# Complex products with real and imaginary part side by side, in the state-space tables of a two-layer trunk

**Profile.** One profiled execution on the slowest core, in us unless ns is written; L12 is line 12 of the kernel. 1 busy time (PEld: TensorE's weight loads), 2 busy tenths in 40 slices (PEclk: granted clock), 3 DMA queues, 4 the chain that ended last, 5 costly groups with the idle time before them and its releaser, 6 DMA issues.

```text
span 1116.0 us, 18771 instructions
## 1 busy us (share of the span) xinstructions
PE 1073.5 (96%) x7606; PEld 985.4 (88%) x7606; DVE 778.4 (70%) x893; ACT 590.0 (53%) x796; POOL 276.4 (25%) x285
## 2 busy tenths in 40 slices
PE   6899999959999999999999999999999899999997
PEld 6899999958999888888998888888988788888897
DVE  6678776877667777766687776676455677776676
ACT  6644435622236565655565555454577656565543
POOL 8799998970001100000220000011011110000021
PEclk9999999989999999999999999999999999999998
DMA  8455655522136556566555666656433455656552
GB/s 211 155 184 174 184 169 152 167 62 75 40 114 198 170 179 200 182 199 192 182 180 176 192 189 189 191 186 194 147 111 101 133 178 183 197 183 199 189 181 74
DMA packets 179675, 183.07 MB, mean 164 GB/s; under 512 B 16128, under 2 KB 173456, under 8 KB 179600
## 3 DMA queue, kind: packets, MB, share of 16 engines
q1 hardware_dynamic: 179456, 181.99, 52.7%
q10 hardware_dynamic: 144, 0.04, 0.0%
HBM read 180.95 MB, written 1.05 MB: 163 GB/s over the span
## 4 chain that ended last, share of the span: by engine, by line
PE 68%; POOL 18%; DVE 6%; ACT 4%; issue 3%; DMA 1%; POOLq 0%; SPq 0%; DVEq 0%; ACTq 0%
PE acc L1786 32%; PE acc L1788 16%; POOL tmp L514 7%; DVE w_lo L979 3%; POOL w_in_state L514 3%; POOL w_state_out L514 3%; POOL small L514 3%; PE bank L1464 2%; PE bank L1465 2%; PE bank L1466 2%; PE acc L1464 2%; PE acc L1465 2%; PE acc L1466 2%; ACT w_hi L643 1%; DVE op_both L992 1%
## 5 line engine op out<-in xcount | busy, mean ns | idle before, releaser
L979 DVE TENSOR_TENSOR w_lo<-raw,w_hi 128x1024 fp32r<-128x1024 f32 x346 | 449.7, 1309 | 203.9 <-ACT w_hi L643 202.5
L643 ACT ACTIVATE w_hi<-raw 128x1024 fp32r<-128x1024 f32 x346 | 356.9, 1040 | 230.9 <-PE acc L1788 89.9
L1786 PE MATMUL acc<-op_both,w_hi 128*128 128x512 f32 x1056 | 368.7, 393 | 1.2 <-DVE op_both L992 0.6
L1788 PE MATMUL acc<-op_both,w_lo 128*128 128x256 f32 x1056 | 295.8, 280 | 0.0
L1786 PEld LDWEIGHTS acc<-op_both,w_hi 128*128 128x128 f32 x1056 | 197.6, 187 | 46.0 <-issue 1.7
L1788 PEld LDWEIGHTS acc<-op_both,w_lo 128*128 128x128 f32 x1056 | 199.9, 189 | 0.0
L1464 PE MATMUL bank<-op_both,w_hi 128*128 128x256 f32 x576 | 170.5, 296 | 22.2 <-DVE op_both L992 13.8
L1786 PE MATMUL acc<-g_all,w_hi 128*128 128x512 f32 x528 | 183.2, 392 | 0.0
L1465 PE MATMUL bank<-op_both,w_lo 128*128 128x256 f32 x576 | 165.8, 288 | 0.0
L1466 PE MATMUL bank<-op_both,w_hi 128*128 128x256 f32 x576 | 165.7, 288 | 0.0
L468 POOL TENSOR_TENSOR square_sum<-squares 128x512 f32<-128x512 f32 x9 | 12.9, 1429 | 593.2 <-issue 591.9
(11 more groups left out here) (319 smaller groups left out, 1642.4 us busy)
## 6 DMA issues: line engine op xcount, KB each, us to landing
raw<-in_ffn_w_dram SPq DMA_DIRECT2D x258, 512.0 KB, 4.0
raw<-in_sb_w_qkv_dram SPq DMA_DIRECT2D x24, 512.0 KB, 3.9
raw<-in_s_w_glu_dram SPq DMA_DIRECT2D x16, 512.0 KB, 3.4
raw<-in_ple_gate_dram SPq DMA_DIRECT2D x16, 512.0 KB, 3.8
raw<-in_s_w_in_dram SPq DMA_DIRECT2D x8, 512.0 KB, 3.4
raw<-in_sb_w_o_dram SPq DMA_DIRECT2D x8, 512.0 KB, 3.4
raw<-in_ffn_w_dram SPq DMA_DIRECT2D x12, 256.0 KB, 3.2
raw<-in_ple_proj_dram SPq DMA_DIRECT2D x4, 512.0 KB, 3.6
```

The lines of the kernel that those rows point to most:

```text
L643: act.activation(w_hi[:, slot, 0:width], raw[:, slot, 0:width], ACT.Copy).then_inc(hi_done, 1)
L979: dve.tensor_tensor(w_lo[:, slot, 0:width], raw[:, slot, 0:width], w_hi[:, slot, 0:width].bitcast(F32), ALU.subtract).then_inc(lo_done, 1)
L1786: pe.matmul(pairs[h][:, m].rearrange("p i t -> p (i t)"), wh, x.rearrange("p i t -> p (i t)"), start=first, stop=False, skip_group_check=True)
L1788: return pe.matmul(pairs[h][:, m, 0, :], wl, x[:, 0, :], start=False, stop=last, skip_group_check=True)
```

**Old kernel.**

| what | value |
|---|---|
| median of three runs | 1120.37 us (1120.13 to 1124.22) |
| the profiled execution | 1117.72 us, span 1116.0 us |
| TensorE matmul busy | 1073.5 us (96%), 7606 matmuls |
| VectorE busy | 778.4 us (70%) |
| ScalarE busy | 590.0 us (53%) |
| GpSimd busy | 276.4 us (25%), 285 instructions |
| chain that ended last, GpSimd's share | 18% of the span |
| HBM read | 180.95 MB, 163 GB/s over the span |

**Computes.**

```python
for i in range(DEPTH):                      # DEPTH = 2
    h = h + 0.5 * swiglu(rmsnorm(h, ffn1_norm[i]), ffn1_w1[i], ffn1_w3[i], ffn1_w2[i])
    hn = rmsnorm(h, mix_norm[i])
    m = s5_mixer(hn, ...) if i % 2 == 0 else stick_breaking_mixer(hn, ...)
    h = h + m
    h = h + 0.5 * swiglu(rmsnorm(h, ffn2_norm[i]), ffn2_w1[i], ffn2_w3[i], ffn2_w2[i])
    gate = jax.nn.sigmoid(rmsnorm(h, ple_norm[i]) @ ple_gate[i])
    h = h + (p[i] @ ple_proj[i]) * gate
return rmsnorm(h, final_norm)
```

```python
dt = jnp.exp(log_dt)[:, None]
mag = jnp.exp(lam_re * dt)
abar_re, abar_im = mag * jnp.cos(lam_im * dt), mag * jnp.sin(lam_im * dt)
den = lam_re * lam_re + lam_im * lam_im
fr = ((abar_re - 1.0) * lam_re + abar_im * lam_im) / den
fi = (abar_im * lam_re - (abar_re - 1.0) * lam_im) / den
bbar_re = fr[..., None] * bre - fi[..., None] * bim
bbar_im = fr[..., None] * bim + fi[..., None] * bre
...   # s[t] = abar * s[t-1] + bbar u[t];  y = Re(c s)
```

**Modification.** A complex product took six operations: four real products, a difference and a sum. Where both parts of the left factor lie beside each other, both are now multiplied at once with the real and then with the imaginary part of the right factor, into two scratch tiles of twice the width; a difference and a sum follow as before, four operations in all. The weight tables (`joined`), the powers and the doublings of the phasors use this form; the last doubling keeps the six operations, and the square of the phasor behind it, which nothing reads, is left out. The tiles `turn_cos` and `turn_sin` become the two halves of one tile.

```diff
@@ -149,8 +149,8 @@
         w_in_state = sb("w_in_state", [P, 2, NQ, TAU, 2, H])
         w_state_out = sb("w_state_out", [P, 2, NQ, TAU + 1, 2, H])
         z_ops = sb("z_ops", [P, 2, NB, 4, T], F32R, at=spot["w_in_state"])
-        turn_cos = sb("turn_cos", [P, NQ, NC])
-        turn_sin = sb("turn_sin", [P, NQ, NC])
+        turn = sb("turn", [P, 2, NQ, NC])
+        turn_cos, turn_sin = turn[:, 0], turn[:, 1]
         decay = sb("decay", [P, NQ, NC])
         within = [sb(f"within{i}", [P, NQ // 2, P], at=half_1[1 - i]) for i in range(2)]
         x_scaled = sb("x_scaled", [P, KD, T], at=half_1[0])
@@ -544,13 +544,31 @@
                     tt(y, a_im, b_re)
                     tt(o_im, x, y, ALU.add)
 
+                def complex_product(o, a, b_re, b_im, xy):
+                    x, y = xy
+                    tt(x, a, b_re)
+                    tt(y, a, b_im)
+                    tt(o[:, 0], x[:, 0], y[:, 1], ALU.subtract)
+                    tt(o[:, 1], x[:, 1], y[:, 0], ALU.add)
+
+                def pair(i):
+                    return small[:, i:i + 2, :]
+
+                def scratch_of(n):
+                    return [tmp[:, i, 0:2 * n * NQ].rearrange("p (i j q) -> p i j q", i=2, j=n) for i in range(2)]
+
+                def scratch_pair():
+                    return [t[:, :, 0, :] for t in scratch_of(1)]
+
+                a_all = small[:, A:A + 8, :].rearrange("p (i j) q -> p i j q", i=2)
+                f_all = small[:, F:F + 8, :].rearrange("p (i j) q -> p i j q", i=2)
                 a_re = [None] + [sm(A + j) for j in range(4)]
                 a_im = [None] + [sm(A + 4 + j) for j in range(4)]
                 f_re, f_im = [sm(F + j) for j in range(4)], [sm(F + 4 + j) for j in range(4)]
-                wide = [tmp[:, i, 0:3 * NQ].rearrange("p (j q) -> p j q", j=3) for i in range(2)]
-
-                def alike(x, n):
-                    return x.unsqueeze(1).broadcast_to([P, n, NQ])
+
+                def alike(x, n=1):
+                    return x.unsqueeze(1).broadcast_to([P, 2, NQ]) if n == 1 else \
+                        x.unsqueeze(1).unsqueeze(1).broadcast_to([P, 2, n, NQ])
                 tt(a_re[1], sm(mag), sm(cos))
                 tt(a_im[1], sm(mag), sm(sin))
 
@@ -563,57 +581,53 @@
                 tt(sm(fi), sm(t0), sm(t1), ALU.subtract)
                 tt(f_re[0], sm(fr), sm(t2))
                 tt(f_im[0], sm(fi), sm(t2))
-                product(a_re[2], a_im[2], a_re[1], a_im[1], a_re[1], a_im[1], sm(t0), sm(t1))
-                product(small[:, A + 2:A + 4, :], small[:, A + 6:A + 8, :], small[:, A:A + 2, :], small[:, A + 4:A + 6, :],
-                        alike(a_re[2], 2), alike(a_im[2], 2), *(x[:, 0:2] for x in wide))
-                product(small[:, F + 1:F + 4, :], small[:, F + 5:F + 8, :], small[:, A:A + 3, :], small[:, A + 4:A + 7, :],
-                        alike(f_re[0], 3), alike(f_im[0], 3), *wide)
+                complex_product(a_all[:, :, 1, :], a_all[:, :, 0, :], alike(a_re[1]), alike(a_im[1]), scratch_pair())
+                complex_product(a_all[:, :, 2:4, :], a_all[:, :, 0:2, :], alike(a_re[2], 2), alike(a_im[2], 2), scratch_of(2))
+                complex_product(f_all[:, :, 1:4, :], a_all[:, :, 0:3, :], alike(f_re[0], 3), alike(f_im[0], 3), scratch_of(3))
 
                 def over(x, n):
                     return x.unsqueeze(2).broadcast_to([P, NQ, n])
-                xy = [tmp[:, i, 0:NQ * H].rearrange("p (q h) -> p q h", h=H) for i in range(2)]
-
-                def both(o, part, j, op):
-                    for e in range(2):
-                        r = slice(64 * e, 64 * e + 64)
-                        tt(o[r, part, :, j, e, :], xy[0][r], xy[1][r], op)
+
+                def over_both(x, n):
+                    return x.unsqueeze(1).unsqueeze(3).broadcast_to([P, 2, NQ, n])
+                xy = [tmp[:, i, 0:2 * NQ * H].rearrange("p (i q h) -> p i q h", i=2, h=H) for i in range(2)]
+
+                def joined(o, j, values, p_re, p_im, signs):
+                    tt(xy[0], values[:, :], over_both(p_re, H))
+                    tt(xy[1], values[:, :], over_both(p_im, H))
+                    for part, op in enumerate(signs):
+                        for e in range(2):
+                            r = slice(64 * e, 64 * e + 64)
+                            tt(o[r, part, :, j, e, :], xy[0][r, part], xy[1][r, 1 - part], op)
                 for tau in range(TAU):
-                    p_re, p_im = over(f_re[TAU - 1 - tau], H), over(f_im[TAU - 1 - tau], H)
-                    tt(xy[0], p_re, b_in[:, 0])
-                    tt(xy[1], p_im, b_in[:, 1])
-                    both(w_in_state, 0, tau, ALU.subtract)
-                    tt(xy[0], p_re, b_in[:, 1])
-                    tt(xy[1], p_im, b_in[:, 0])
-                    both(w_in_state, 1, tau, ALU.add)
+                    joined(w_in_state, tau, b_in, f_re[TAU - 1 - tau], f_im[TAU - 1 - tau], (ALU.subtract, ALU.add))
 
                 pool.wait_ge(state_zeroed, 4)
                 for j in range(1, TAU + 1):
                     if j == TAU:
                         pool.memset(within[0][:, :, :], 0.0).then_inc(weights_ready, 1)
-                    p_re, p_im = over(a_re[j], H), over(a_im[j], H)
-                    tt(xy[0], c_in[:, 0], p_re)
-                    tt(xy[1], c_in[:, 1], p_im)
-                    both(w_state_out, 0, j, ALU.add)
-                    tt(xy[0], c_in[:, 1], p_re)
-                    tt(xy[1], c_in[:, 0], p_im)
-                    both(w_state_out, 1, j, ALU.subtract)
+                    joined(w_state_out, j, c_in, a_re[j], a_im[j], (ALU.add, ALU.subtract))
                 pool.wait_ge(state_first, 4)
                 pool.memset(within[1][:, :, :], 0.0).then_inc(weights_ready, 1)
                 for _ in range(2):
                     tt(sm(mag), sm(mag), sm(mag))
 
-                e_re, e_im = sm(E), sm(E + 1)
-                product(e_re, e_im, sm(cos), sm(sin), sm(cos), sm(sin), sm(t0), sm(t1))
-                product(sm(fr), sm(fi), e_re, e_im, e_re, e_im, sm(t0), sm(t1))
-                link(pool.memset(turn_cos[:, :, 0:1], 1.0))
-                link(pool.memset(turn_sin[:, :, 0:1], 0.0))
-                n, cur, new = 1, (sm(fr), sm(fi)), (e_re, e_im)
-                while n < NC:
-                    xn = [tmp[:, i, 0:NQ * n].rearrange("p (q c) -> p q c", c=n) for i in range(2)]
-                    product(turn_cos[:, :, n:2 * n], turn_sin[:, :, n:2 * n], turn_cos[:, :, 0:n], turn_sin[:, :, 0:n],
-                            over(cur[0], n), over(cur[1], n), *xn)
-                    product(*new, *cur, *cur, sm(t0), sm(t1))
+                def times_itself(o, a):
+                    complex_product(pair(o), pair(a), alike(sm(a)), alike(sm(a + 1)), scratch_pair())
+                times_itself(E, cos)
+                times_itself(fr, E)
+                link(pool.memset(turn[:, 0, :, 0:1], 1.0))
+                link(pool.memset(turn[:, 1, :, 0:1], 0.0))
+                n, cur, new = 1, fr, E
+                while n < NC // 2:
+                    xn = [tmp[:, i, 0:2 * NQ * n].rearrange("p (i q c) -> p i q c", i=2, c=n) for i in range(2)]
+                    complex_product(turn[:, :, :, n:2 * n], turn[:, :, :, 0:n],
+                                    over_both(sm(cur), n), over_both(sm(cur + 1), n), xn)
+                    times_itself(new, cur)
                     cur, new, n = new, cur, 2 * n
+                xn = [tmp[:, i, 0:NQ * n].rearrange("p (q c) -> p q c", c=n) for i in range(2)]
+                product(turn_cos[:, :, n:2 * n], turn_sin[:, :, n:2 * n], turn_cos[:, :, 0:n], turn_sin[:, :, 0:n],
+                        over(sm(cur), n), over(sm(cur + 1), n), *xn)
                 ts(decay[:, :, :], over(sm(mag), NC), 1.0, 0.0)
                 pool.memset(decay[:, :, 0:1], 0.0).then_inc(turns_ready, 1)
 
```

**Outcome.** Change in run time: -0.31%.

The changed kernel takes 1117.95 us (median of 8 runs, 1116.72 to 1119.46), the kernel before, measured again beside it, 1121.12 us (8 runs): a ratio of 0.9969, with a 95% interval of 0.9959 to 0.998. It is faster by 3.2 us, not by the 13 forecast.

What follows compares the result with a forecast made beforehand. TensorE was taken to bound the first feed-forward stage, with GpSimd's late tables stalling what follows. Saving about 20 us there would bring TensorE's next step 13 to 14 us sooner: 1107 us, between 1102 and 1113.

Steps and rivals of the forecast that it cites:

- GpSimd's tables end about 20 us sooner: First feed-forward stage: joined products, squarings, doublings and parameter products save GpSimd about 20 us, so the norm could start near 219.
- joining a pair of products: Weight tables: one 1024-column product for two of 512 spares 0.4 us; 16 pairs give 6.5 us.
- The stall behind the stage: After the first feed-forward stage: ScalarE's 13.53 us wait for the norm's sum goes; TensorE's next step starts 13 to 14 us sooner.
- the clock need not dip: Behind the first feed-forward stage: without the stall TensorE's clock need not fall, counted within the 13 to 14 us gained.
- The time by which the tables are done too early buys nothing: End of GpSimd's tables: a surplus of some 6 us before the norm can start brings no gain.
- Longer GpSimd operations may hold VectorE a little, which TensorE's lead absorbs: First feed-forward stage: VectorE's weight splitting may be held a little longer by joined operations; TensorE's lead should absorb it.
- The contrary case: Weight tables: 32 joined operations each hold VectorE up to 0.9 us longer, TensorE starves some 26 us: about 1133 us; slower 0.04.

**Why the prediction was wrong.**

The forecast was 1107 us, between 1102 and 1113; the kernel took 1117.95. The main cause is in the feed-forward stage, beside which GpSimd builds the tables: its joined operations, up to 1024 columns each, hold the subtraction by which VectorE makes the low part of each weight chunk (2.33 us on average between 60 and 150 us instead of 1.74). So TensorE waits 8.7 us for low parts where it waited 1.1, and the stage ends 9.75 us later, at 234.2 us. That takes back three quarters of the 12.8 us that the removed stall behind the stage was worth. With the weight tables' products alone put back to 512 columns the kernel took 1113.04 us.

- *GpSimd's tables end about 20 us sooner.* Right: they ended at 216.75 us instead of 238.8; 219 was forecast. One term was mis-sized: joining a pair of products was to spare 0.4 us, with GpSimd's waits taken as a share of its time. The two groups of weight products went from 53.3 to 41.5 us and the additions from 61.9 to 64.9; with 16 gaps of 0.07 us that is 9.9 us, not 6.5. That fits a wait that comes once per operation.
- *The stall behind the stage, where ScalarE stands until GpSimd gets to the norm's first sum, goes and is worth 13 to 14 us.* Right, to within a microsecond: ScalarE's wait of 13.53 us vanished, and from the stage's end to the first scaling of the next product it is 12.3 us instead of 25.1. That the clock need not dip there was right too: from 225 to 252 us it was granted at 1.00, before at 0.81. A kernel with no tensor-tensor operation wider than 512 columns and 24 of the weight tables' products left out, its tables long done, took 1106.22 us, 15.3 less than before beside it (1121.51), 2.1 of them from a stage that ended sooner.
- *The time by which the tables are done too early buys nothing.* Half right. They were done 17 us before the norm wanted them, and that surplus had a price: with the weight products at 512 columns the tables ended 10 us later and the kernel was 4.9 us faster.
- *Longer GpSimd operations may hold VectorE a little, which TensorE's lead absorbs.* This step failed. VectorE's idle time before its subtractions, 16.8 of 90 us, was all the room there was, and 2.1 us of it were left; TensorE waited. The contrary case was named, but priced at 26 us, with 4 chances in 100 of a loss; what came, 9.75 us, was under half of that, enough to undo the forecast though not to make a loss.
- *What was not seen:* the last phasor doubling was 1024 columns wide before, too, and ran at 220 to 235 us, for the most part behind the stage's end, in the stall. Tables that end sooner bring it into the stage. With only the weight products joined, TensorE had one wait of 4.9 us beside it, and the kernel took 1120.99 us, as before. In the changed kernel with the weight products put back to 512 columns, splitting the phasor operations as well brought the stage's end from 230.0 to 226.4 us.

Of the 9.75 us, putting the weight products back to 512 columns gave back 4.2 and doing the same with the phasors' operations another 3.6. The clock is in both figures: with the weight products alone put back, a wait of 4.5 us near the stage's end was followed by some 5 us at a granted clock of 0.50, which cost about 2.2 us; with the phasors too, the wait was 2.6 us and the clock stayed at 1.00. Of the 2 us that stay, 1.5 are this wait, 2.6 us instead of 1.1. About 0.4 us, by estimate, belong to the one execution: its clock between 30 and 40 us was granted at 0.66 instead of 0.83, and by 60 us it had done three matmuls fewer. Why 512-column products still hold the subtraction longer than before (1.92 against 1.74 us) is open.

That the length of one operation sets the holding, more than GpSimd's load, was shown by forming each 1024-column product as four of 256: the subtraction fell to 1.53 us between 60 and 150 us, with GpSimd busy for 85.1 of the 90 us as against 86.3 with 512 columns, at an eighth less work done. The Trainium skill, page "GPSIMD Engine Reference", section "8. Key points", says of GpSimd: "Shares its SBUF interfaces with VectorE", with contention for VectorE instructions in a 2-port mode or with two SBUF inputs. The traces agree: the subtraction, which reads two SBUF tiles, went from 1.22 us alone to 2.93 beside 1024-column products, while the scaling `a_n`, which reads one operand from PSUM, took 0.68 us in the kernel before and in the changed one.

**What to carry to other kernels.**

Fewer and longer operations on an engine that holds up another are not free: here the other waited for the end of the operation beside it, so the length of a single one was a cost beside their sum. Before making such operations longer, read how much idle time the other engine has in just that stretch, and whether it feeds the engine that bounds the stage. And work that is moved forward in time can bring its old collisions to where they count: ask what will run beside it there.

**What the hardware showed that was not expected.**

- GpSimd and VectorE took turns by whole instructions. Twice in a row the subtraction ended 1.09 us after the GpSimd product beside it, at 209.13 after 208.04 and at 211.98 after 210.89 us; the product between them took 2.77 instead of 1.92 us. It is the same behind GpSimd's additions of 64x512: in the kernel before a subtraction ended at 63.45 us, 1.08 after an addition that ended at 62.37. The holding per subtraction grew with the length of GpSimd's products: 0.3, 0.7 and 1.1 us with 256, 512 and 1024 columns, and 0.5 with 512 in the kernel before.
- A wait of TensorE could cost more than its length. Behind a single wait of 4.5 us, in the changed kernel with its weight products put back to 512 columns, 24 matmuls took 5.0 us at a granted clock of 0.50, where they take 2.8 at full clock; behind the waits of up to 1.9 us in the changed kernel's stage, from 60 us on, it stayed at 1.00.
- The same stage, untouched by the change, took 186.64 us from norm to norm in the profiled execution of before (368.07 to 554.71) and 188.54 in that of after (364.61 to 553.15), at a granted clock of 1.00 in both. What makes these 2 us is open; single spans should not be compared to that precision.
